# Channel sums of squares as an upper and a lower half, angle steps moved back in VectorE's order, and the last two banks of the output seeded in the middle of the last stage

## The chip, the cores and the metric

The kernel runs on one core of a Trainium2 chip. The metric is the time of one execution on the device in microseconds (us), the median over runs. Engines are named as in the profile: PE is TensorE (matmuls; PEld its weight loads), DVE is VectorE, ACT is ScalarE, POOL is GpSimd, SP is SyncE, which here only issues DMAs. Each engine works through its own instructions in the order in which they are written; between engines there are semaphores, and an instruction that waits on one holds up all that stands behind it on its engine.

## The reference

The program computes one layer of a streaming encoder on 512 rows (tokens) of 1024 channels in float32. What matters here is cut out of it:

```python
def rms_norm(x, g):
    xf = x.astype(jnp.float32)
    y = xf * lax.rsqrt(jnp.mean(xf * xf, axis=-1, keepdims=True) + EPS)
    return (y * g.astype(jnp.float32)).astype(x.dtype)
...
    for l in range(DEPTH):
        h = rms_norm(x, norm_mix_g[l])
        x = x + hybrid_mixer(h, w_in[l], ..., cos, sin)
        h = rms_norm(x, norm_mem_g[l])
        x = x + mem_xattn(h, rms_norm(mem, mem_norm_g[l]), w_mq[l], w_mkv[l], w_mo[l])
        h = rms_norm(x, norm_ffn_g[l])
        x = x + conv_ffn(h, w_up[l], conv_w[l], conv_b[l], w_down[l])
    return rms_norm(x, final_norm_g)
```

So there are four norms of x by rows: before the mixer, before the cross-attention into 256 memory tokens (here "the memory norm"), before the feed-forward part ("the feed-forward norm"), and at the end ("the final norm"). cos and sin come from angles, position times frequency, which have to be reduced by whole turns before ScalarE's sine can take them.

## The kernel before

**Products.** Every weight matrix is read from HBM in "slots" of up to 128x2048 elements into one of two buffers `raw`. ScalarE copies a slot to `wH` (type float32r, the upper part of each number), VectorE subtracts to get `wL` (the lower part): `hi(n)` and `lo(n)` for slot n. The activations stand in the same way as `hH` and `hL`, with channels on the partitions. TensorE then forms each product from three float32r matmuls (upper x upper, upper x lower, lower x upper); a pair of 128x512 tiles over 8 channel blocks is 48 matmuls. Slots alternate between the two buffers, so `hi` and `lo` of the next but one slot can run when TensorE is done with a slot. TensorE enters a slot when `lo_ready` says that its `lo` is done, and DVE's reading of an earlier slot's banks is counted in `taken`.

**Start.** Rows of x arrive in halves; TensorE transposes them (`x_half`); ScalarE makes `hH` from the transposed banks (`h_upper`, in k order, woven with the parts of the first slot, `first_hi`); DVE makes `hL` (`h_lower`) and the lower part of the first slot (`first_lo(0)` to `first_lo(2)`). TensorE's first product needs `first_lo(0)` and `h_lower(0)`. The angles are made on DVE too: four products position x frequency, and `turns_off(0)`, `turns_off(1)`, `turns_off(2)`, each of which takes whole turns off at one scale (four instructions).

**The two norms in the middle.** With channels on the partitions, the sum of squares of a row is a sum over partitions and over 8 channel blocks. `new_x` on ScalarE squares each block of the new x into `sqr`; POOL adds the 8 blocks up in `ssqT` (semaphore `x_acc`). `row_sums` on TensorE then multiplies `ssqT` by a matrix of ones, which sums over the partitions and puts the sum on all of them, in bank 4 (semaphore `n_ms`). ScalarE takes the root (`n_std`), DVE the reciprocal (`norm_row`), and the result `rstd_row` scales the products' columns when DVE reads them out of the banks. `row_sums` is one float32 matmul, which the profile lists as two instructions.

For the memory norm, TensorE's order is: slot N_MK (keys of heads 0 and 1, width 256, 48 matmuls), `row_sums`, slot N_MQ (queries of heads 0 and 1), slot N_MK+2 (keys of heads 2 and 3), `a_scores(0)` (12 matmuls of width 256), slot N_MQ+2 (other queries). ScalarE's order is `hi(N_MQ)`, the upper parts of the keys, the root after `n_ms`, `hi(N_MK+2)`, `query_upper` of head 0, `hi(N_MQ+2)`. DVE's order is `lo(N_MQ)`, the lower parts of the keys, `lo(N_MK+2)`, `norm_row(1)`, `read_T` (two reads of the queries), `query_lower(0)`, `lo(N_MQ+2)`. For the feed-forward norm, `row_sums` stands in `first_up` (L1175) after 36 of the 48 matmuls of the first slot of `w_up`.

**End.** The product with `w_down` is formed from seven smaller products of halves: a stage over pairs (L1204), then 18 "late" steps m (L1216), on ScalarE `late_upper(m)`, on DVE `late_lower(m)`. Late steps 12 to 17 add into banks 0 and 1, which hold the upper 512 columns of rows 0 to 255 (row blocks t = 0 and 1); their last three steps run first for t = 0, then for t = 1. Before that, ScalarE's `seeds` copies x (`res`) into the banks, so that the residual is in the sum. At the end DVE's `added` takes bank minus `uv` into `otok`, ScalarE squares and sums it (`square_of`) and takes the root (`std`), DVE takes the reciprocal and scales with the gain (`scaled`), and the rows go out by DMA.

Of the kernel before, what the change touches and what calls it, by code (L numbers as in the profile page):

```python
# [29 lines left out]
P = 128  # L30
# [115 lines left out]
def hybrid_layer(nc, x, mem, positions, norm_mix_g, w_in, swa_sinks, hg_lb_logits, hg_norm_g, w_branch,  # L146
# [3 lines left out]
    with ctx:  # L150
# [19 lines left out]
        ones = fixed("ones", [P, 8])  # L170
# [39 lines left out]
        assert T + 2048 <= nc.sbuf_usable_end  # L210
# [75 lines left out]
        ssqT = at("ssqT", U[4] + 4 * KIB, [P, S])  # L286
        memtok = at("memtok", U[2], [P, MT, D])
# [333 lines left out]
        def _(pool):  # L621
# [40 lines left out]
            for k in range(2 * KD):  # L662
                pool.wait_ge(x_sq, k + 1)
                if k % KD == 0:
                    if k:
                        pool.wait_ge(n_ms, 1)
                    pool.tensor_copy(ssqT[:, :], sqr[:, :]).then_inc(x_acc, 1)
                else:
                    pool.wait_ge(x_acc, k)
                    pool.tensor_tensor(ssqT[:, :], ssqT[:, :], sqr[:, :], ALU.add).then_inc(x_acc, 1)  # L670

# [5 lines left out]
        def _(pe):  # L677
# [71 lines left out]
            def column_sums(groups, bank, done):  # L749

                for c, tiles in enumerate(groups):
                    for m, a in enumerate(tiles):
                        last = pe.matmul(ps[:, bank, c:c + 1], a, ones[:, 0:1], start=m == 0,
                                         stop=m == len(tiles) - 1)
                last.then_inc(done, 1)


            def row_sums(a, bank, done):

                pe.matmul(ps[:, bank, :], ones[:, 0:1].to_broadcast([P, P]), a, start=True, stop=True).then_inc(done, 1)  # L760
# [354 lines left out]
            pe.wait_ge(x_acc, KD)  # L1115
            row_sums(ssqT[:, :], 4, n_ms)
            pair_T(Slot(N_MQ), hH, hL, ready=x_lo)
# [57 lines left out]
            def first_up(n):  # L1175
# [3 lines left out]
                for ks in (range(KD - 2), range(KD - 2, KD)):  # L1179
# [7 lines left out]
                    if ks[0] == 0:  # L1187
                        pe.wait_ge(x_acc, 2 * KD)
                        row_sums(ssqT[:, :], 4, n_ms)
# [62 lines left out]
        def _(act):  # L1252
# [180 lines left out]

            def new_x(n, c, e, gain, between=None):
# [10 lines left out]
                if e.c:  # L1445
                    act.wait_ge(x_acc, e.n())
# [16 lines left out]
            hi(Slot(N_MQ))  # L1463
            keys_upper(Slot(N_MK), 0)
# [105 lines left out]

            act.wait_ge(n_ms, 2)
# [19 lines left out]
            def square_of(t, c, sem):  # L1591
                q.settle()
                do(junk2[:, :], otok[:, t, S * c:S * c + S], ACT.Square, sem, accum_out=ostat[:, t, c:c + 1])
# [9 lines left out]
            for m in range(STEPS):  # L1603
# [9 lines left out]
                elif m == 5:  # L1613
                    act.wait_ge(d_out, 3)
                    seeds((0, 1), 1, 0)
# [17 lines left out]
            for t in range(2):  # L1633
                act.wait_ge(d_out, 10 + t)
                square_of(t, 1, None)
                q.settle()
                act.wait_ge(o_inv, 6)
                std(t, 1)
# [8 lines left out]
        def _(dve):  # L1647
# [21 lines left out]
            q.sig(dve.memset(ones[:, :], 1.0))  # L1669
# [31 lines left out]
            q.settle()  # L1701
            dve.wait_ge(inv_in, 16)
            for t in range(NT):
                ts(ang[:, t, :], invf[:, :], posf[:, t:t + 1], None, ALU.mult)
            turns_off(0)
# [20 lines left out]
            h_lower(3)  # L1726
            turns_off(1)
            turns_off(2)
            first_lo(2)
            for k in range(4, KD):  # L1730
                h_lower(k)
            lo(Slot(1))
# [600 lines left out]
            for m in range(STEPS):  # L2333
# [14 lines left out]
                elif m == 7:  # L2348
                    dve.wait_ge(d_out, 4)
                    dve.wait_ge(x2_in, 528)  # L2350
                    for t in (2, 3):
                        y = as_res(otok[:, t, S:D])
                        tt(y, res_half(t, 1), y, ALU.subtract, d_out if t == 3 else None)
                elif m == 9:
# [19 lines left out]
            part((0, 1), 0)  # L2374
            for t in range(2):
                dve.wait_ge(d_sum, 9 + t)
                added(t, 0, uv, 1, ALU.subtract, d_out)
# [3 lines left out]
                scaled(t, S * t, D, o_fin)  # L2381
# [39 lines left out]
```

## Time and profile before

| | |
|---|---|
| Runs | 928.58 us median of 3 (928.54, 928.58, 929.57) |
| The profiled execution | 928.34 us, of which 926.5 us are its span (first to last instruction) |
| Granted TensorE clock, mean | 0.998 |
| Busy | PE 915.9 us (99%), DVE 628.0 (68%), ACT 405.2 (44%), POOL 99.4 (11%) |
| Chain that ended last | PE 96%, DVE 2%, DMA, ACT and others 0% each |

The 1.84 us between the profiled execution's time and its span lie before the first and after the last instruction. Busy time is an average over the whole span; the chain says which engine the end waited for at each moment.

### The profile page before, as it was taken

Reading aid. Unit: us, or ns where it says so; the run is one execution under the profiler, and the core shown is the slowest. Engines: PE = TensorE matmul, PEld = TensorE weight load, DVE = VectorE, ACT = ScalarE, POOL = GpSimd, SP = SyncE. Lnnn points to the kernel's source line nnn. Section 1 sums busy time; section 2 is a strip of 40 time slices with the busy share of each in tenths; the row PEclk is TensorE's granted clock in tenths of the full one; section 3 lists DMA queues with packets and bytes.
Section 4 is the critical chain, followed back from the end, with each engine's and each line's share of the span. In section 5 each row is a group of like instructions: output and inputs, shape, how many; then the busy total and the mean of one; then the engine's idle time right before and its main releaser. Section 6 shows DMA issues by size and latency. Waiting matters only on the chain.

```text
span 926.5 us, 11546 instructions
## 1 busy us (share of the span) xinstructions
PE 915.9 (99%) x4494; PEld 762.9 (82%) x4494; DVE 628.0 (68%) x752; ACT 405.2 (44%) x474; POOL 99.4 (11%) x116
## 2 busy tenths in 40 slices
PE   8999999999999999999999999999999999999997
PEld 6888888888888888888888988888888888888886
DVE  5887555554779466666545658678877677777786
ACT  6464211432365542433433646443333443455684
POOL 0024242300241000000021004100000000000002
PEclk9999999999999999999999999999999999999999
DMA  7558899124798827633324224333355533255563
GB/s 221 180 158 234 209 247 253 46 80 114 171 220 191 215 63 198 159 99 100 118 91 137 69 69 137 91 91 91 91 134 141 132 91 91 91 177 204 175 211 131
DMA packets 137477, 132.48 MB, mean 143 GB/s; under 512 B 6650, under 2 KB 115294, under 8 KB 137182
## 3 DMA queue, kind: packets, MB, share of 16 engines
q1 hardware_dynamic: 127438, 108.62, 39.2%
q0 software_dynamic: 9856, 23.07, 11.3%
q8 instruction: 26, 0.43, 0.2%
q10 hardware_dynamic: 144, 0.26, 0.1%
q14 instruction: 13, 0.11, 0.0%
HBM read 122.23 MB, written 25.17 MB: 159 GB/s over the span
## 4 chain that ended last, share of the span: by engine, by line
PE 96%; DVE 2%; DMA 0%; ACT 0%; SPq 0%; issue 0%; DVEq 0%
PE ps L685 74%; PE ps L1204 6%; PE ps L1216 5%; PE ps L1080 5%; PE ps L739 1%; PE ps L823 1%; PE ps L1108 1%; DVE wL L1651 0%; PE ps L921 0%; PE ps L887 0%; DMA invf<-in_consts 0%; PE ps L847 0%; PE ps L942 0%; PE ps L907 0%; DVE cu L1658 0%; PE ps L849 0%
## 5 line engine op out<-in xcount | busy, mean ns | idle before, releaser
L685 PE MATMUL ps<-hH,wH 128*128 128x512 f32 x784 | 307.9, 393 | 2.5 <-DVE wL L1651 2.1
L685 PE MATMUL ps<-hH,wL 128*128 128x512 f32 x784 | 305.2, 389 | 0.0
L685 PE MATMUL ps<-hL,wH 128*128 128x512 f32 x784 | 305.2, 389 | 0.0
L1651 DVE TENSOR_TENSOR wL<-raw,wH 128x2048 fp32r<-128x2048 f32 (+3 forms) x119 | 209.5, 1768 | 63.3 <-ACT wH L1256 63.0
L1256 ACT ACTIVATE wH<-raw 128x2048 fp32r<-128x2048 f32 (+3 forms) x119 | 175.9, 1487 | 143.3 <-PE ps L685 132.1
L685 PEld LDWEIGHTS ps<-hH,wH 128*128 128x128 f32 x784 | 147.2, 188 | 34.9 <-DVE wL L1651 3.5
L685 PEld LDWEIGHTS ps<-hH,wL 128*128 128x128 f32 x784 | 147.2, 188 | 31.0
L685 PEld LDWEIGHTS ps<-hL,wH 128*128 128x128 f32 x784 | 147.2, 188 | 29.9 <-issue 0.2
L1256 ACT ACTIVATE ca<-za,par 128x512 f32<-128x512 f32 x22 | 18.0, 816 | 100.4 <-DVE za L1651 100.4
L1658 DVE SCALAR_TENSOR_TENSOR ca<-za,par,ca 128x512 f32<-128x512 f32 x44 | 33.1, 752 | 25.6 <-ACT ca L1256 23.4
L1658 DVE SCALAR_TENSOR_TENSOR cu<-zu,par,cu 128x512 f32<-128x512 f32 x44 | 33.1, 752 | 25.4 <-ACT cu L1256 23.3
L1256 ACT ACTIVATE gate<-gate 128x512 f32<-128x512 f32 x24 | 15.2, 632 | 72.8 <-DVE gate L1651 72.7
L674 POOL TENSOR_TENSOR g<-otok,gainF 128x512 f32<-128x512 f32 x1 | 5.4, 5419 | 328.3 <-DVE otok L1651 328.3
L1651 DVE TENSOR_TENSOR sL<-pair,sH 128x512 fp32r<-128x512 f32 (+2 forms) x29 | 25.0, 863 | 16.2 <-ACT sH L1256 16.2
L1204 PE MATMUL ps<-wH,sH 128*128 128x512 f32 x88 | 34.4, 390 | 0.2 <-DVE wL L1651 0.2
L1256 ACT ACTIVATE sH<-pair 128x512 fp32r<-128x512 f32 (+2 forms) x29 | 22.2, 765 | 28.1 <-PE ps L1204 19.0
L1204 PE MATMUL ps<-wH,sL 128*128 128x512 f32 x88 | 34.2, 389 | 0.0
L1204 PE MATMUL ps<-wL,sH 128*128 128x512 f32 x88 | 34.2, 389 | 0.0
L1256 ACT ACT_TABLE_LOAD x26 | 33.4, 1283 | 1.2 <-PEq L2411 0.8
L1256 ACT ACTIVATE ca<-ca 128x512 f32<-128x512 f32 x22 | 13.9, 633 | 36.8 <-DVE ca L1658 36.8
L635 POOL DMA_DIRECT2D t<-in_w_down x11 | 6.3, 569 | 192.6 <-PE ps L685 125.7
L1256 ACT ACTIVATE hH<-xT,par 128x512 fp32r<-128x512 f32 x16 | 11.6, 722 | 33.9 <-DVE xT L1651 33.9
(319 smaller groups left out, 1460.7 us busy)
## 6 DMA issues: line engine op xcount, KB each, us to landing
raw<-in_w_in SPq DMA_DIRECT2D x57, 512.0 KB, 4.9
raw<-in_w_up SPq DMA_DIRECT2D x44, 512.0 KB, 4.6
t<-in_w_down POOLq DMA_DIRECT2D x66, 256.0 KB, 5.8
raw<-t SPq DMA_DIRECT2D x11, 768.0 KB, 4.7
raw<-in_w_branch SPq DMA_DIRECT2D x24, 256.0 KB, 4.9
t<-t POOLq DMA_DIRECT2D x22, 256.0 KB, 9.9
raw<-in_w_down SPq DMA_DIRECT2D x10, 512.0 KB, 4.1
raw<-in_w_out SPq DMA_DIRECT2D x8, 512.0 KB, 4.4
```

The lines of the kernel that those rows point to most:

```text
L635: pool.dma_start(t123[a, 1, :], w_down[0, a, 0:S]).then_inc(t_sum, 16)
L674: pool.tensor_tensor(g11[:, :], otok[:, 1, 0:S], gainF[:, 0:S], ALU.mult).then_inc(d_gain, 1)
L685: last = pe.matmul(out_ap, a, b, start=start and k + m == 0, stop=stop and m == 2 and k == len(terms) - 1)
L739: last = pe.transpose(out_ap, in_ap, ident[0:k, 0:k])
L823: last = pe.matmul(o, a, b, start=True, stop=True)
L1080: last = pe.matmul(ps[:, 2 * n.s + e, :], x, y[:, k, :], start=k + m == 0, stop=k == KD - 1 and m == 2)
L1108: last = pe.matmul(ps[:, h ^ 2, :], mV[:, m, P * h:P * h + P], mPT[h % 2][:, m, :], start=m == 0, stop=m == MT - 1)
L1204: last = pe.matmul(ps[:, b + t, :], x, w[s][:, S * q:S * q + S], start=i == 0 and j == 0, stop=i == NP - 1 and j == 2, skip_group_check=True)
L1216: last = pe.matmul(ps[:, b + t, :], x, w[s][:, f], start=False, stop=m % NG == NG - 1 and j == 2, skip_group_check=True)
L1256: q.sig(act.activation(out_ap, in_ap, fn, **kw), sem)
L1651: q.sig(dve.tensor_tensor(out_ap, a, b, op), sem)
L1658: q.sig(dve.scalar_tensor_tensor(out_ap, a, s, b, op0, op1), sem)
```

## The change

It has three parts.

1. **Row sums.** After POOL's last addition of a norm, ScalarE copies `ssqT` to `ssqH` (float32r, `sum_upper`), POOL subtracts to get `ssqL`, and `row_sums` becomes two float32r matmuls, ones x `ssqH` and ones x `ssqL`. `x_acc` counts 9 instead of 8 a norm, the ninth being POOL's subtraction. For the memory norm, `row_sums` moves from ahead of slot N_MQ to the middle of it, between its two tiles. For the feed-forward norm it stays where it was.
2. **Angles.** The four products and `turns_off(0)` go from ahead of `h_lower(0)` to behind `h_lower(3)`, and `turns_off(2)` from ahead of `first_lo(2)` to behind `h_lower(7)`.
3. **Seeds and end.** The seeding of banks 0 and 1 at late step 5 moves from ScalarE (a copy of `res`) to DVE, which writes `res` minus `uv`. At the end the two `added` go away: ScalarE squares from the bank, and DVE's last scaling reads the bank.

The core of the diff (types and places of tiles, and the semaphore counts in `new_x`, are left out):

```diff
             for k in range(2 * KD):
-                pool.wait_ge(x_sq, k + 1)
+                norm = k // KD
+                pool.wait_ge(x_sq, k + norm + 1)
...
+                if k % KD == KD - 1:
+                    pool.wait_ge(x_sq, k + norm + 2)
+                    pool.tensor_tensor(ssqL[:, :], ssqT[:, :], ssqH[:, :].bitcast(F32), ALU.subtract).then_inc(x_acc, 1)
...
-            def row_sums(a, bank, done):
-
-                pe.matmul(ps[:, bank, :], ones[:, 0:1].to_broadcast([P, P]), a, start=True, stop=True).then_inc(done, 1)
+            def row_sums(norm, bank, done):
+                pe.wait_ge(x_acc, (norm + 1) * (KD + 1))
+                for a in (ssqH, ssqL):
+                    last = pe.matmul(ps[:, bank, :], ones[:, 0:1].to_broadcast([P, P]), a[:, :], start=a is ssqH,
+                                     stop=a is ssqL)
+                last.then_inc(done, 1)
...
             pair_T(Slot(N_MK), memH, memL, width=M)
-            pe.wait_ge(x_acc, KD)
-            row_sums(ssqT[:, :], 4, n_ms)
-            pair_T(Slot(N_MQ), hH, hL, ready=x_lo)
+            n = Slot(N_MQ)
+            enter(n)
+            tile_product(n, 0, KD, 256, 0, KD, hH, hL, first_done, ready=x_lo)
+            row_sums(0, 4, n_ms)
+            tile_product(n, 1, KD, 256, 0, KD, hH, hL, slot_done)
...
                     if ks[0] == 0:
-                        pe.wait_ge(x_acc, 2 * KD)
-                        row_sums(ssqT[:, :], 4, n_ms)
+                        row_sums(1, 4, n_ms)
...
+            def sum_upper(norm):
+
+                act.wait_ge(x_acc, norm * (KD + 1) + KD)
+                do(ssqH[:, :], ssqT[:, :], ACT.Copy, x_sq)
...
             hi(Slot(N_MQ))
+            sum_upper(0)
             keys_upper(Slot(N_MK), 0)
...
+            sum_upper(1)
             act.wait_ge(n_ms, 2)
...
-                elif m == 5:
-                    act.wait_ge(d_out, 3)
-                    seeds((0, 1), 1, 0)
...
             for t in range(2):
-                act.wait_ge(d_out, 10 + t)
-                square_of(t, 1, None)
+                act.wait_ge(d_sum, 9 + t)
+                square_of(t, 1, None, ps[:, t, :])
...
-            q.settle()
-            dve.wait_ge(inv_in, 16)
-            for t in range(NT):
-                ts(ang[:, t, :], invf[:, :], posf[:, t:t + 1], None, ALU.mult)
-            turns_off(0)
...
             h_lower(2)
             h_lower(3)
+            q.settle()
+            dve.wait_ge(inv_in, 16)
+            for t in range(NT):
+                ts(ang[:, t, :], invf[:, :], posf[:, t:t + 1], None, ALU.mult)
+            turns_off(0)
             turns_off(1)
-            turns_off(2)
             first_lo(2)
             for k in range(4, KD):
                 h_lower(k)
+            turns_off(2)
...
+                elif m == 5:
+                    dve.wait_ge(x2_in, 528)
+                    dve.wait_ge(d_out, 3)
+                    for t in range(2):
+                        tt(as_res(ps[:, t, :]), res_half(t, 1), as_res(uv[:, t, :]), ALU.subtract, d_seed)
...
+            def last_half(t, sem):
+                stt(otok[:, t, S:D], ps[:, t, :], ostat[:, t, 3:4], gainF[:, S:D], ALU.mult, ALU.mult, sem)
+
             for t in range(2):
-                dve.wait_ge(d_sum, 9 + t)
-                added(t, 0, uv, 1, ALU.subtract, d_out)
                 dve.wait_ge(o_sum, 7 + t)
                 inverse(t)
                 q.settle()
-                scaled(t, S * t, D, o_fin)
+                last_half(t, o_fin if t else None)
+                if t == 0:
+                    scaled(t, 0, S, o_fin)
```

**Where instructions stand now.** At the start, DVE before, from the copy of the positions on (`ang` and `whole` are the angle steps, `hL` is `h_lower`, `wL_55` is `first_lo`):

```order
L1661 COPY posf<-ps 128x4 [waits pos_T,pos_f]
L1655 TENSOR_SCALAR ang<-invf,posf 128x32 [waits inv_in,dve_step]
L1655 TENSOR_SCALAR ang<-invf,posf 128x32 x3
L1654 TENSOR_SCALAR whole_98<-ang 128x128 [waits dve_step]
L1655 TENSOR_SCALAR whole_98<-whole_98 128x128 [waits dve_step]
L1658 SCALAR_TENSOR_TENSOR ang<-whole_98,ang 128x128 [waits dve_step] x2
L1658 SCALAR_TENSOR_TENSOR hL<-ps,par,hH 128x512 [waits h_hi]
L1651 TENSOR_TENSOR wL_55<-raw_51,wH_53 128x512 [waits first_half]
```

and DVE of the change from the same copy on:

```order
L1676 COPY posf<-ps 128x4 [waits pos_T,pos_f]
L1673 SCALAR_TENSOR_TENSOR hL<-ps,par,hH 128x512 [waits h_hi]
L1666 TENSOR_TENSOR wL_55<-raw_51,wH_53 128x512 [waits first_half]
L1673 SCALAR_TENSOR_TENSOR hL<-ps,par,hH 128x512 [waits h_hi]
L1666 TENSOR_TENSOR wL_55<-raw_51,wH_53 128x512 [waits first_half]
L1673 SCALAR_TENSOR_TENSOR hL<-ps,par,hH 128x512 [waits h_hi] x2
L1670 TENSOR_SCALAR ang<-invf,posf 128x32 [waits inv_in,h_ready]
```

The first `hL` and `wL` now stand directly behind the copy; the angle steps come after the fourth `hL`.

At the memory norm, ScalarE of the change from `hi(N_MQ)` to `hi(N_MQ+2)` (`wH_53` and `wH_54` are the two buffers; before, the same rows stood there without the second):

```order
L1266 ACTIVATE wH_53<-raw_51 128x2048 [waits slot_done,raw_in0]
L1266 ACTIVATE ssqH<-ssqT 128x512 [waits x_acc]
L1266 ACTIVATE mkH<-ps 128x256 [waits first_done]
L1266 ACTIVATE mkH<-ps 128x256 [waits slot_done]
L1266 ACT_TABLE_LOAD
L1266 ACTIVATE rstd_row<-ps,eps 128x512 [waits n_ms]
L1266 ACTIVATE wH_54<-raw_52 128x2048 [waits slot_done,raw_in1]
L1266 ACTIVATE mqH<-mq 128x512 [waits taken]
L1266 ACTIVATE wH_53<-raw_51 128x2048 [waits slot_done,raw_in0]
```

The root `rstd_row`, which waits for `n_ms`, stands ahead of `hi(N_MK+2)` as it did; what it waits for has moved on TensorE. There, before, from the end of slot N_MK on:

```order
L685 MATMUL ps<-memH,wL_56 128x256
L760 MATMUL ps<-ssqT,ones 128x512 [waits x_acc]
L685 MATMUL ps<-hH,wH_53 128x512 [waits x_lo,taken,lo_ready]
L685 MATMUL ps<-hL,wH_53 128x512
L685 MATMUL ps<-hH,wL_55 128x512
```

and in the change, from the last block of the first tile of slot N_MQ on (24 matmuls of that tile stand ahead of the row sums):

```order
L691 MATMUL ps<-hH,wH_53 128x512 [waits x_lo]
L691 MATMUL ps<-hL,wH_53 128x512
L691 MATMUL ps<-hH,wL_55 128x512
L767 MATMUL ps<-ssqH,ones 128x512 [waits x_acc]
L767 MATMUL ps<-ssqL,ones 128x512
```

The row sums now stand behind 24 matmuls of the queries, and the first matmul of the queries, with its wait for `lo_ready`, directly behind the keys.

## Rows read from the trace of the kernel before

**Rows 1.** Timeline of PE, first product: start us, duration us, instruction, [idle <- releaser]

```profile
10.75 0.50 PE L685 MATMUL ps<-hH,wH 128*128 128x512 f32 x1 [2.12 <-DVE wL L1651]
```

**Rows 2.** Timeline of DVE at the start

```profile
7.58 0.68 DVE L1655 TENSOR_SCALAR ang<-invf,posf 128x32 f32<-128x32 f32 x4 [0.81 <-DMA invf<-in_consts]
...
9.35 0.74 DVE L1658 SCALAR_TENSOR_TENSOR hL<-ps,par,hH 128x512 fp32r<-128x512 f32 x1
10.01 0.68 DVE L1651 TENSOR_TENSOR wL<-raw,wH 128x512 fp32r<-128x512 f32 x1
...
13.31 0.23 DVE L1654 TENSOR_SCALAR whole<-ang 128x128 f32<-128x128 f32 x1
...
16.02 1.22 DVE L1651 TENSOR_TENSOR wL<-raw,wH 128x1024 fp32r<-128x1024 f32 x1 [0.39 <-ACT wH L1256]
...
22.73 2.29 DVE L1651 TENSOR_TENSOR wL<-raw,wH 128x2048 fp32r<-128x2048 f32 x1 [2.07 <-ACT wH L1256]
```

**Rows 3.** Timeline of ACT at the start

```profile
7.74 0.69 ACT L1256 ACTIVATE hH<-ps,par 128x512 fp32r<-128x512 f32 x1 [5.48 <-PE ps L763]
8.60 0.63 ACT L1256 ACTIVATE wH<-raw 128x512 fp32r<-128x512 f32 x1 [0.17 <-DMA raw<-in_w_in]
9.13 0.67 ACT L1256 ACTIVATE hH<-ps,par 128x512 fp32r<-128x512 f32 x1
```

**Rows 4.** Timeline of PE at the memory norm

```profile
496.37 1.02 PE L760 MATMUL ps<-ssqT,ones 128*128 128x512 f32 x2
...
497.46 0.40 PE L685 MATMUL ps<-hL,wH 128*128 128x512 f32 x1
...
515.33 0.40 PE L685 MATMUL ps<-hH,wH 128*128 128x512 f32 x1
```

**Rows 5.** Pieces of the chain that ended last: start us, us, what

```profile
490.78 5.75 PE ps L685 x48
...
583.82 220.44 PE ps L685 x972
...
875.50 45.14 PE ps L1216 x198
```

**Rows 6.** Timeline of DVE at the memory norm

```profile
494.63 2.29 DVE L1651 TENSOR_TENSOR wL<-raw,wH 128x2048 fp32r<-128x2048 f32 x1 [1.57 <-ACT wH L1256]
...
500.79 2.29 DVE L1651 TENSOR_TENSOR wL<-raw,wH 128x2048 fp32r<-128x2048 f32 x1 [3.20 <-ACT wH L1256]
503.00 3.35 DVE L2125 RECIPROCAL rstd_row<-rstd_row 128x512 f32<-128x512 f32 x1
...
511.53 2.29 DVE L1651 TENSOR_TENSOR wL<-raw,wH 128x2048 fp32r<-128x2048 f32 x1 [1.11 <-ACT wH L1256]
```

**Rows 7.** Timeline of ACT at the memory norm

```profile
498.27 0.69 ACT L1256 ACTIVATE rstd_row<-ps,eps 128x512 f32<-128x512 f32 x1
498.85 1.91 ACT L1256 ACTIVATE wH<-raw 128x2048 fp32r<-128x2048 f32 x1
509.06 0.63 ACT L1256 ACTIVATE mqH<-mq 128x512 fp32r<-128x512 f32 x1 [8.30 <-DVE mq L1651]
```

**Rows 8.** Timeline of POOL, the last two additions of the feed-forward norm

```profile
575.86 1.29 POOL L670 TENSOR_TENSOR ssqT<-ssqT,sqr 128x512 f32<-128x512 f32 x1 [0.80 <-ACT sqr L1256]
579.36 2.88 POOL L670 TENSOR_TENSOR ssqT<-ssqT,sqr 128x512 f32<-128x512 f32 x1 [2.22 <-ACT sqr L1256]
```

**Rows 9.** Timeline of PE at the feed-forward norm

```profile
582.79 1.02 PE L760 MATMUL ps<-ssqT,ones 128*128 128x512 f32 x2
```

**Rows 10.** Timeline of DVE, the lower weights of late step 7

```profile
889.85 1.22 DVE L1651 TENSOR_TENSOR wL<-raw,wH 128x1024 fp32r<-128x1024 f32 x1
```

**Rows 11.** Timeline of DVE and ACT after the last matmul

```profile
920.66 0.69 DVE L1651 TENSOR_TENSOR otok<-ps,uv 128x512 f32<-128x512 f32 x1
921.38 0.63 ACT L1256 ACTIVATE junk<-otok 128x512 f32<-128x512 f32 x1 [2.35 <-DVE otok L1651]
```

**Rows 12.** Stretch table: us, busy us of PE, PEld, DVE, ACT, POOL, granted clock, DMA share, GB/s

```profile
8.00:11.00 3.00, 0.88 (x7) 0.69 (x6) 2.86 (x9) 2.83 (x6) 0.00 (x0) 1.00 0.93 318
```

More of the change, by code:

```diff
@@ L169, in hybrid_layer @@
         ident = fixed("ident", [P, P])
-        ones = fixed("ones", [P, 8])
+        ones = fixed("ones", [P, 8], F32R)
         par = fixed("par", [P, R_ALL])
@@ L209, in hybrid_layer @@
         memst = at("memst", T + 2016, [P, 8])
-        assert T + 2048 <= nc.sbuf_usable_end
+        assert T + 4096 <= nc.sbuf_usable_end
         xtok = at("xtok", U_R, [P, NT, D])
@@ L286, in hybrid_layer @@
         ssqT = at("ssqT", U[4] + 4 * KIB, [P, S])
+        ssqH = at("ssqH", T + 2 * KIB, [P, S], F32R)
+        ssqL = at("ssqL", U[4] + 6 * KIB, [P, S], F32R)
         memtok = at("memtok", U[2], [P, MT, D])
@@ L668, in _ @@
                 else:
-                    pool.wait_ge(x_acc, k)
+                    pool.wait_ge(x_acc, k + norm)
                     pool.tensor_tensor(ssqT[:, :], ssqT[:, :], sqr[:, :], ALU.add).then_inc(x_acc, 1)
+                if k % KD == KD - 1:
+                    pool.wait_ge(x_sq, k + norm + 2)
+                    pool.tensor_tensor(ssqL[:, :], ssqT[:, :], ssqH[:, :].bitcast(F32), ALU.subtract).then_inc(x_acc, 1)
             pool.wait_ge(g_row, 16)
@@ L752, in column_sums @@
                     for m, a in enumerate(tiles):
-                        last = pe.matmul(ps[:, bank, c:c + 1], a, ones[:, 0:1], start=m == 0,
+                        last = pe.matmul(ps[:, bank, c:c + 1], a, ones[:, 0:1].bitcast(F32), start=m == 0,
                                          stop=m == len(tiles) - 1)
                 last.then_inc(done, 1)
-            def row_sums(a, bank, done):
-                pe.matmul(ps[:, bank, :], ones[:, 0:1].to_broadcast([P, P]), a, start=True, stop=True).then_inc(done, 1)
+            def row_sums(norm, bank, done):
[4 more added lines that the diff above has]
+                last.then_inc(done, 1)
             def x_tile(t, k):
@@ L1445, in new_x @@
                 if e.c:
-                    act.wait_ge(x_acc, e.n())
+                    act.wait_ge(x_acc, e.n() + e.n() // KD)
                 do(sqr[:, :], t, ACT.Square, x_sq)
@@ L1589, in _, with square_of @@
                 down_weights(i)
-            def square_of(t, c, sem):
+            def square_of(t, c, sem, src=None):
                 q.settle()
-                do(junk2[:, :], otok[:, t, S * c:S * c + S], ACT.Square, sem, accum_out=ostat[:, t, c:c + 1])
+                do(junk2[:, :], otok[:, t, S * c:S * c + S] if src is None else src, ACT.Square, sem,
+                   accum_out=ostat[:, t, c:c + 1])
             def std(t, c):
@@ L1666, in lo @@
                 tt(wL[n.s][:, 0:width], raw[n.s][:, 0:width], wH[n.s][:, 0:width].bitcast(F32), ALU.subtract, lo_ready)
-            q.sig(dve.memset(ones[:, :], 1.0))
+            q.sig(dve.memset(ones[:, :].bitcast(F32), 1.0))
             q.sig(dve.memset(restart[:, :], 1.0))
```

## The prediction

> **What bounds the kernel now.** I read the page's chain first: TensorE makes up 96% of it, and in the middle it is one unbroken run of matmuls, for example 972 in 220.44 us, 0.227 us each [rows 5]. So a part of this change counts only by what it does to TensorE: fewer passes, an earlier start, an earlier end, or a new wait. Then I read the timelines at the four places that the diff touches.
>
> At the start TensorE's first product waits 2.12 us for VectorE [rows 1]; the reader is to see that VectorE itself was waiting for a DMA and then made angles (7.58 to 9.35) while ScalarE's first `hH` was done at 8.43 [rows 2, 3]. At the memory norm TensorE doesn't wait: the row sums start at 496.37, the second matmul of the queries at 497.46, so the row sums cost 1.09 less one matmul, 0.86 us [rows 4]. At the end VectorE takes 0.69 us for `added` before ScalarE can square [rows 11].
>
> **Angles.** Without them VectorE can make the first `hL` from 8.43 on. `first_lo(0)` then waits for ScalarE's `wH`, ready at 8.60 + 0.63 = 9.23 [rows 3], and starts at 9.26 instead of 10.01 [rows 2]; the `hL` ahead of it, 0.74 long from 8.46, is no later. The next `hL` needs `hH` at 9.80 [rows 3] and comes at 9.86 instead of 10.61. Everything behind keeps its distance: gain **0.75**. The moved work has cover: two `turns_off` took from 13.31 to 16.02 - 0.39, so 1.16 each, and products with `turns_off(0)` 1.77 [rows 2]. In the change 1.77 + 1.16 run from about 12.5 to 15.5, and `first_lo(2)` couldn't start before 16.0 anyway, since it waits for ScalarE. The other 1.16 fits into the 2.07 us that VectorE waits ahead of slot 1 [rows 2]. Without that cover the gain would shrink by at most 1.16 and turn into a small loss.
>
> **Memory norm, TensorE.** Two float32r passes should cost 2 x 0.227 = 0.45; no row shows ones as weights in this type, so the bounds are 0.45 (the 972) and 0.86 (as before); I take 0.45, since it is the type of the 972. But the old row sums were cover: `lo(N_MQ)` ends at 494.63 + 2.29 = 496.92 [rows 6], 0.55 after TensorE arrives at 496.37. Now TensorE waits there until 496.98 (the hop of 0.06 and the 0.10 by which a first matmul after a wait is longer than the 0.40 of others are those of the first product, [rows 1, 2, 4]). So the queries' first tile runs from 496.98 to 496.98 + 0.10 + 24 x 0.227 = 502.52, the row sums to 502.97, and their result is written 0.16 later (1.02 listed less 0.86 of pace, [rows 4]): 503.13. POOL's subtraction is ready long before: ScalarE copies at 494.6 to 495.2, and even at 2.88 [rows 8] it ends near 498.1.
>
> **Memory norm, the chain behind `n_ms`.** The result used to be there near 497.4 and now comes at 503.13. Queued behind ScalarE's root are `hi(N_MK+2)`, `query_upper` and `hi(N_MQ+2)`; behind that, on VectorE, `lo(N_MK+2)`, the reciprocal, the two reads, and `lo(N_MQ+2)`, which TensorE needs. Step by step: root starts at 503.17; `hi` 0.58 later (498.27 to 498.85) for 1.91 [rows 7]; `lo` 0.03 later, at 505.69; reciprocal 2.21 after that (500.79 to 503.00), at 507.90, for 3.35 [rows 6]; two reads, 0.69 each by the like of [rows 11], to 512.63; `query_upper` 0.04 later, 0.63 less the overlap of 0.11 that root and `hi` show, to 513.19; `hi(N_MQ+2)` 1.91, to 515.10; `lo(N_MQ+2)` 0.03 later for 2.29, to 517.42; hop 0.06: **517.48**. TensorE's own work from 502.97 is 5.44 for the second tile, 5.75 for 48 key matmuls [rows 5], and 12 x 0.12 = 1.44 for `a_scores(0)`: it arrives at 515.60 and waits 1.88. It began that slot at 515.33 before [rows 4], and now begins at 517.48: loss **2.15**, or 2.25 with the slower first matmul. On the way it just gets what it needs: `lo(N_MK+2)` at 507.98 for 508.41, `query_lower(0)` near 514.0 for 514.16. Behind that, head 0's softmax has VectorE later by 3.6 (511.53 before, 515.13 now) and TensorE by 2.2; the next thing late would be head 1's scores, about 1 us away.
>
> **Feed-forward norm.** TensorE is at the row sums at 582.79 [rows 9], and POOL's last addition ends at 579.36 + 2.88 = 582.24 [rows 8], just in time. Now ScalarE's copy (0.63, as `mqH`, [rows 7]) and POOL's subtraction (1.29 where alone, [rows 8]) come between. Hops from POOL are in no row; the bounds are 0.03 (ScalarE to VectorE) and a few tenths, I take 0.07 three times: 582.24 + 0.63 + 1.29 + 0.21 = 584.37, a wait of 1.58; with 0.10 for the first matmul and 0.45 instead of 0.86, loss **1.27**. Root, reciprocal and the first reads shift with it. The subtraction's price is the doubt: additions of one form took 1.29 and 2.88 us, the long one begun during a VectorE subtraction from SBUF [rows 8]. The Trainium skill, "SBUF — State Buffer", section "Who interferes with whom", says that a GpSimd instruction that reads SBUF and a VectorE instruction with two SBUF inputs exclude each other for a whole instruction, whichever came first. VectorE has nothing of that kind at 583, so by that rule it is 1.29 and the sum is as below; by the long row it would be 2.88 and the sum 1.6 more.
>
> **Late stage and end.** Step 5 gets two VectorE instructions of about 0.69 [rows 11]: 1.38 more. The tightest step behind is 7: its lower weights end at 889.85 + 1.22 = 891.07 [rows 10], and TensorE gets there after 78 of the late matmuls, 875.50 + 78 x 0.228 = 893.28 [rows 5]. 2.2 us of slack less 1.38 hide it; without them it would cost up to 1.38. ScalarE's two copies go at no gain: it isn't waited for there. At the end ScalarE squares from the bank at 920.66 instead of 921.38: gain **0.72** [rows 11]. The added half-row scaling of t = 0 lies inside the 15 matmuls (3.4 us) of t = 1.
>
> **Sum.** -0.75 + 2.25 + 1.27 - 0.72 = +2.05, say **+2.0 us**. On the profiled execution that is 928.34 + 2.0 = 930.3; the runs' median is 0.24 above that execution, so I forecast **930.6 us**. A measurement of this kernel tells about 0.2% (1.86 us) from no change, and the forecast lies only just above that.
>
> **The rivals.**
> - *The query chain keeps up.* If the work from `n_ms` to `lo(N_MQ+2)` took under 12.6 us (TensorE's 5.44 + 5.75 + 1.44) instead of 14.3, the wait of 1.88 and its 0.10 would go: 2.05 - 1.98 = +0.1, 928.7, not slower. For it: slot times here are tight and some starts overlap. Against it: 1.7 us are missing, and the long items (3.35 reciprocal, 1.91, 2.29) are measured and stand in one line on in-order engines. 0.13.
> - *The feed-forward wait is small.* If POOL's addition really ends earlier than listed (at 1.29 instead of 2.88), the wait vanishes: about +0.4, 929.0. For it: POOL's spans are rough. Against it: it was begun beside VectorE's `lo`. 0.12.
> - *More waits.* VectorE's late step misses TensorE (up to +1.4), the subtraction takes 2.88 (+1.6), or TensorE runs at its lower clock after a wait: at 1.2 instead of 2.4 GHz one tile of 24 matmuls would cost some 5.4 more. Against the last: after a stretch with only 0.88 of 3 us busy the granted clock stayed 1.00, the higher level [rows 12]. The Trainium skill ("TensorE: Matmul & The Clock Gate", section "Why this matters for your kernels") warns that idle gaps drop the clock to half; these two gaps are shorter than the 2.12 of [rows 1]. 932 to 936. 0.11.
> - *It does what it looks like:* both row sums 0.41 cheaper, no new wait: -0.75 - 0.72 - 0.82 = -2.3, 926.3. Against it: both waits above must be absent together. 0.04.
>
> **How the numbers follow.** My forecast has 0.60, with its own range 929.8 to 931.4 (hops, the 0.45 to 0.86 of the passes, overlaps of starts). Of it about 0.42 lies above 930.44, where 0.2% begins, and 0.18 below. Same: 0.18 + 0.13 + 0.12 = 0.43; slower: 0.42 + 0.11 = 0.53; faster: 0.04. The range goes from the second rival's 929.0 to 931.8, which leaves out the first rival, the gains and the largest losses.
>
> **What would show it.** First product matmul near 10.0 instead of 10.75. A PE wait of about 1.9 us on VectorE's `wL` at the second query slot, and of about 0.5 at the first. A PE wait of about 1.6 us on POOL at the feed-forward row sums. Row sums listed as two matmuls 0.23 apart. Between the last matmul and the square, no `added`; the tail 0.7 shorter. I am wrong if TensorE shows no wait at the query slot, if POOL's subtraction isn't 1.3, or if the clock falls.

## The result, and the profile after

The changed kernel takes **930.46 us** (median of 20 runs, 929.94 to 933.01); the kernel before, run beside it, 928.66 (20 runs, 928.10 to 930.14). The ratio is 1.0018, with a 95% interval of 1.0012 to 1.0024: 1.8 us slower, just inside what counts as no change. The forecast was 930.6 within 929.0 to 931.8. The profiled execution took 930.50 us with a span of 928.7, so 2.16 us more than the one before.

Where the time went is read from the chain of work that ended last, at stretches that do the same matmuls in both kernels. Of before, two pieces that were not shown yet (start, duration, what):

```profile
26.50 10.92 PE ps L685 x48
...
527.87 0.87 PE ps L739 x8
```

and of the changed kernel the same two, and those that answer to [rows 4, 5, 9]:

```profile
25.92 10.92 PE ps L691 x48
...
502.13 0.48 PE ps L767 x2
...
529.54 0.87 PE ps L745 x8
...
586.70 220.45 PE ps L691 x972
...
878.41 45.14 PE ps L1226 x198
```

The reader subtracts the starts. TensorE is 0.58 us early after the start (25.92 for 26.50), 1.67 late behind the memory norm (529.54 for 527.87), so that norm cost 2.25; 2.88 late behind the feed-forward row sums (586.70 for 583.82), another 1.21; 2.91 late at the last 198 matmuls. The end gives 0.75 back, as the tail below shows: -0.58 + 2.25 + 1.21 + 0.03 - 0.75 = +2.16.

The timeline of the changed kernel at the start (start, duration, instruction, idle time before it and who ended it):

```profile
7.59 0.66 PE L772 MATMUL ps<-ident,xtok 128*128 128x128 f32 x4 [0.73 <-DMA xtok<-in_x]
8.74 0.75 DVE L1673 SCALAR_TENSOR_TENSOR hL<-ps,par,hH 128x512 fp32r<-128x512 f32 x1 [2.19 <-ACT hH L1266]
9.41 0.68 DVE L1666 TENSOR_TENSOR wL<-raw,wH 128x512 fp32r<-128x512 f32 x1
10.15 0.50 PE L691 MATMUL ps<-hH,wH 128*128 128x512 f32 x1 [1.23 <-DVE wL L1666]
...
22.17 2.29 DVE L1666 TENSOR_TENSOR wL<-raw,wH 128x2048 fp32r<-128x2048 f32 x1 [0.89 <-ACT wH L1266]
```

VectorE now waits for ScalarE and not for angles [rows 2], and the moved turns are hidden: ahead of slot 1 it still waits 0.89 us for ScalarE's weights.

At the memory norm:

```profile
494.62 2.87 POOL L676 TENSOR_TENSOR ssqL<-ssqT,ssqH 128x512 fp32r<-128x512 f32 x1 [0.98 <-ACT ssqH L1266]
496.40 0.50 PE L691 MATMUL ps<-hH,wH 128*128 128x512 f32 x1 [0.44 <-DVE wL L1666]
502.64 0.69 ACT L1266 ACTIVATE rstd_row<-ps,eps 128x512 f32<-128x512 f32 x1 [4.96 <-PE ps L767]
503.23 1.91 ACT L1266 ACTIVATE wH<-raw 128x2048 fp32r<-128x2048 f32 x1
505.17 2.29 DVE L1666 TENSOR_TENSOR wL<-raw,wH 128x2048 fp32r<-128x2048 f32 x1 [8.16 <-ACT wH L1266]
507.38 3.35 DVE L2140 RECIPROCAL rstd_row<-rstd_row 128x512 f32<-128x512 f32 x1
510.76 1.29 DVE L1666 TENSOR_TENSOR mq<-ps,rstd_row 128x512 f32<-128x512 f32 x2
512.62 1.90 ACT L1266 ACTIVATE wH<-raw 128x2048 fp32r<-128x2048 f32 x1
514.54 2.29 DVE L1666 TENSOR_TENSOR wL<-raw,wH 128x2048 fp32r<-128x2048 f32 x1 [1.11 <-ACT wH L1266]
514.99 0.28 PE L691 MATMUL ps<-mkH,mqL 128*128 128x256 f32 x1
516.89 0.50 PE L691 MATMUL ps<-hH,wH 128*128 128x512 f32 x1 [1.63 <-DVE wL L1666]
```

This is the chain of the prediction: root, `hi(N_MK+2)`, `lo(N_MK+2)`, reciprocal, two reads, `query_upper` (its line is left out), `hi(N_MQ+2)`, `lo(N_MQ+2)`. TensorE is done with `a_scores(0)` (the line at 514.99) and waits 1.63 us at the second query slot. At the feed-forward norm:

```profile
581.03 2.88 POOL L673 TENSOR_TENSOR ssqT<-ssqT,sqr 128x512 f32<-128x512 f32 x1 [2.21 <-ACT sqr L1266]
583.94 0.63 ACT L1266 ACTIVATE ssqH<-ssqT 128x512 fp32r<-128x512 f32 x1 [2.99 <-POOL ssqT L673]
584.65 1.26 POOL L676 TENSOR_TENSOR ssqL<-ssqT,ssqH 128x512 fp32r<-128x512 f32 x1 [0.74 <-ACT ssqH L1266]
585.97 0.50 PE L767 MATMUL ps<-ssqH,ones 128*128 128x512 f32 x1 [1.33 <-POOL ssqL L676]
```

And at the end ScalarE squares right from the bank, where before `added` stood between [rows 11]. Of before, the last scaling:

```profile
922.66 0.75 DVE L1658 SCALAR_TENSOR_TENSOR otok<-otok,ostat,gainF 128x512 f32<-128x512 f32 x1
```

and of the changed kernel the square and the last scaling:

```profile
923.57 0.60 ACT L1266 ACTIVATE junk<-ps 128x512 f32<-128x512 f32 x1 [2.38 <-PE ps L1226]
924.82 0.75 DVE L1673 SCALAR_TENSOR_TENSOR otok<-ps,ostat,gainF 128x512 f32<-128x512 f32 x1
```

The last scaling starts 2.16 us later than before (924.82 for 922.66), with TensorE 2.91 late: 0.75 gained.

### The profile page after: what moved, and what is told of

The parts are those of the page before. It is cut to its first block, busy times and chain, and to the rows that moved or that the text cites. A ratio compares the mean times of both kernels' runs of the same rounds, so it can differ in the third digit from the quotient of the medians.

```text
span 928.7 us, 11550 instructions
## 1 busy us (share of the span) xinstructions
PE 915.8 (99%) x4494; PEld 762.7 (82%) x4494; DVE 627.5 (68%) x753; ACT 405.4 (44%) x474; POOL 103.6 (11%) x118
## 4 chain that ended last, share of the span: by engine, by line
PE 91%; DVE 4%; ACT 2%; issue 1%; DMA 0%; POOL 0%; SPq 0%; DVEq 0%
PE ps L691 69%; PE ps L1214 6%; PE ps L1226 5%; PE ps L1089 5%; DVE wL L1666 1%; PE ps L745 1%; ACT wH L1266 1%; PE ps L832 1%; DVE hL L1673 1%; PE ps L1117 1%; DVE xT L1666 1%; DMA xtok<-in_x 0%; PE ps L930 0%; PE ps L896 0%; PE ps L856 0%
```

## The experiments

Twelve kernels ran, in sets on the same chip as runs of the kernel before. All times in us; the last column is the 95% interval of the ratio to before.

| kernel | median (runs) | lowest to highest | before, median (runs) | ratio |
|---|---|---|---|---|
| e1, angles alone | 927.81 (11) | 927.39 to 928.29 | 928.73 (28) | 0.9976 to 0.9994 |
| e2, end alone | 927.69 (11) | 927.46 to 929.50 | 928.73 (28) | 0.9982 to 1.0000 |
| e3, row sums alone | 932.55 (6) | 931.68 to 933.39 | 928.73 (28) | 1.0024 to 1.0049 |
| e4, root behind the weights | 928.57 (11) | 928.33 to 928.77 | 928.73 (28) | 0.9987 to 1.0005 |
| e5, feed-forward sums late | 933.42 (5) | 931.33 to 933.61 | 929.34 (21) | 1.0029 to 1.0056 |
| e6, both moves | 930.99 (11) | 929.56 to 931.30 | 929.34 (21) | 1.0009 to 1.0027 |
| e7, subtraction twice | 932.75 (5) | 931.53 to 933.41 | 929.34 (21) | 1.0025 to 1.0052 |
| e9, two passes ahead | 929.53 (11) | 929.13 to 929.90 | 929.34 (21) | 0.9998 to 1.0016 |
| e10, weights ahead | 926.83 (11) | 926.73 to 927.76 | 928.74 (27) | 0.9973 to 0.9991 |
| e11, start and end | 926.96 (11) | 926.50 to 927.22 | 928.74 (27) | 0.9969 to 0.9987 |
| e13, start filled | 928.46 (11) | 927.73 to 928.83 | 928.74 (27) | 0.9985 to 1.0003 |
| e12, best parts | 926.73 (8) | 926.29 to 927.38 | 929.24 (12) | 0.9963 to 0.9984 |

One thing has to be known to read it. The times of the kernel before fall into two groups with nothing between them: in the set of 28 runs, 17 lie from 928.20 to 928.90 and 11 from 929.54 to 930.13. How many of each fall into a set moves its median (928.66 to 929.34). e13 is on what makes them; the lower groups of before have medians of 928.35 to 928.58, and where a difference is taken below, it is to that of the same set.

**The three parts apart: e1, e2, e3.** e1 is the kernel before with part 2 of the change, e2 with the edits of the end, e3 with part 1. Of e1:

```diff
-            for t in range(NT):
-                ts(ang[:, t, :], invf[:, :], posf[:, t:t + 1], None, ALU.mult)
-            turns_off(0)
...
             h_lower(3)
...
+            for t in range(NT):
+                ts(ang[:, t, :], invf[:, :], posf[:, t:t + 1], None, ALU.mult)
+            turns_off(0)
             turns_off(1)
-            turns_off(2)
             first_lo(2)
             for k in range(4, KD):
                 h_lower(k)
+            turns_off(2)
```

> The kernel before with the angle steps alone moved. If the start's term stands alone: 0.58 to 0.75 us less than before (0.58 is what TensorE showed in the whole change, 0.75 what was predicted). First product matmul near 10.15, and no new TensorE wait up to the second slots. Rival, the moved turns come out on VectorE's path: the gain is below 0.3 us, with a longer TensorE wait ahead of slot 1.

e1 measured 0.62 us under the lower group of before, and none of its 11 times lies above 928.29. The rival is out: TensorE shows no new wait on VectorE, and its wait ahead of the first product is 1.23 us as in the change. The first product was expected near 10.15 and stands at 10.62 in the profile: in that execution, one of e1's two longest (928.25), the last rows of x landed late.

> The kernel before with the seeds in the last banks and the new end alone. If the end's term stands alone: 0.72 to 0.75 us less than before, ScalarE's square right behind the last matmul of a bank, and no new TensorE wait in the late stage. Rival, the two subtractions in late step 5 cost TensorE something: a TensorE wait on VectorE in steps 6 to 8, and a gain below 0.5 us.

e2's edit is the part of the change's diff on `square_of`, late step 5 and `last_half`. The median of its 8 lower times is 927.68, 0.75 under that of before's lower group (928.43); the other 3 of 11 lie at 928.95 to 929.50. No late step shows a TensorE wait that before hasn't.

> The change's row sums in two passes alone, with start and end as before. If the terms add up: 2.25 + 1.21 = 3.5 us more than before, with TensorE waits of 0.44 and 1.63 at the queries' first and second slot and of 1.33 at the feed-forward row sums. Rival, the waits depend on the start's shift: less than 3.0 us.

e3's edit is the part of the diff on `ssqH`, `ssqL` and `row_sums`. Its times too form two groups, 931.68 to 931.92 and 933.18 to 933.39: the lower one is 3.45 us above before's, as the terms add up (3.46). The waits at the queries' two slots (0.44 and 1.63) and at the feed-forward row sums (1.33) are there.

**What the clock does to the start: e3's profile and e13.** e3's profiled execution belongs to the upper group. TensorE's timeline at the first product:

```profile
10.97 0.50 PE L691 MATMUL ps<-hH,wH 128*128 128x512 f32 x1 [2.15 <-DVE wL L1668]
11.31 0.40 PE L691 MATMUL ps<-hL,wH 128*128 128x512 f32 x1
...
11.84 0.63 PE L691 MATMUL ps<-hH,wH 128*128 128x512 f32 x1
```

and its stretch table (columns as in [rows 12]):

```profile
8.00:11.00 3.00, 0.85 (x9) 0.66 (x7) 2.86 (x11) 3.00 (x6) 0.00 (x0) 1.00 1.00 326
11.00:13.00 2.00, 2.00 (x6) 1.37 (x7) 2.00 (x4) 1.89 (x4) 0.00 (x0) 0.67 1.08 369
13.00:15.00 2.00, 2.00 (x6) 1.63 (x6) 1.79 (x7) 1.89 (x5) 0.00 (x0) 0.50 1.11 287
```

The column to look at is the third from the end, the granted clock. After a wait of 2.15 us it fell to 0.50, the lower of the two levels (1.2 GHz), and a matmul took 0.63 instead of 0.40 us. In the profile before, after a wait of 2.12 and a stretch with nearly the same busy time (0.88 of 3 us), it stayed at 1.00 [rows 1, 12]. From the first product to the 48 matmuls at 26.50 before took 15.75 us; e3 took 27.71 - 10.97 = 16.74, so the fall cost 1.0 us. The first product itself came 0.22 later (10.97 for 10.75); together that is 1.2 us, the distance of the two groups (over the 88 executions of before in these sets, 49 in the lower groups have a median of 928.46 and 39 in the upper ones of 929.70). e13 tests that with six more matmuls that nobody reads (the profile lists each as two), put in front of the wait:

```diff
             x_half(0)
-            busy(3)
+            busy(9)
```

> The kernel before, with six more of the matmuls that keep TensorE busy at the start and whose result nobody reads, so that its wait ahead of the first product is about 0.9 us instead of 2.12. If the upper group of the kernel before's times (929.4 to 930.2, beside 928.1 to 928.9) is executions in which the granted clock falls at the start: no times in the upper group, the lower group as before, 928.1 to 928.9. Rival, the groups come from somewhere else: some 4 of 10 times stay above 929.3.

TensorE's timeline in e13:

```profile
8.15 2.17 PE L768 MATMUL ps<-restart 128*128 128x128 f32 x18
11.14 0.50 PE L685 MATMUL ps<-hH,wH 128*128 128x512 f32 x1 [0.82 <-DVE wL L1651]
```

The first product isn't earlier, but the wait is 0.82, and all 11 times lie at 928.83 or below: the upper group is gone, where 11 of 27 runs of before beside it were in it. So the wait at the start makes the two groups. That it does so through the clock, e3's profile shows for one execution; no execution of before's upper group was profiled. But each execution's mean granted clock is on record: in the mean it is 0.99886 over the 49 lower times of before and 0.99754 over the 39 upper ones. This 0.0013 of a span of 927 us is 1.2 us, again the distance of the groups. (Single values scatter by 0.001, as they hold the end too, where TensorE has no more work.)

**The chain at the memory norm: e4 and e9.**

```diff
             keys_upper(Slot(N_MK), 0)
+            hi(Slot(N_MK + 2))
             act.wait_ge(n_ms, 1)
             do(rstd_row[:, :], ps[:, 4, :], ACT.Sqrt, n_std, scale=1.0 / D, bias=eps[:, 0:1])
-            hi(Slot(N_MK + 2))
```

> The changed kernel with ScalarE's upper weights of the second key slot ahead of the memory norm's root instead of behind it. If it is the chain behind the row sums that makes TensorE wait 1.63 us at the second query slot: the chain is 1.9 us shorter, the wait goes, the loss at the memory norm falls from 2.25 to between 0.2 and 0.6, and the whole is between 0.3 us less and 0.4 us more than before. Rival, it is the place of the row sums between the tiles or their banks: the wait stays and the whole is +1.8 to +2.2 us.

e4's chain:

```profile
26.05 10.92 PE ps L691 x48
...
502.27 0.47 PE ps L767 x2
502.74 25.04 PE ps L691 x144
527.78 0.87 PE ps L745 x8
```

The 144 matmuls from the second query tile on, through the second query slot, are one unbroken piece: the wait is gone, with the row sums still where the change has them. The norm cost (527.78 - 26.05) - (527.87 - 26.50) = 0.36 us instead of 2.25, and the median fell by 1.89 against the change. What is left is the wait at the first query slot and its slower first matmuls, less what the shorter passes save. e9 leaves ScalarE's order as it is and takes the two passes back to where the one pass stood:

```diff
-            n = Slot(N_MQ)
-            enter(n)
-            tile_product(n, 0, KD, 256, 0, KD, hH, hL, first_done, ready=x_lo)
             row_sums(0, 4, n_ms)
-            tile_product(n, 1, KD, 256, 0, KD, hH, hL, slot_done)
+            pair_T(Slot(N_MQ), hH, hL, ready=x_lo)
```

> The changed kernel with the memory norm's two passes ahead of the queries' slot, where the one long pass stood. POOL's lower part is there at 497.5, so TensorE waits about 1.1 us for it instead of 0.44 for the weights, but the chain to the second query slot starts 4.5 us earlier: if it is the late result that costs the 1.63 us, that wait goes, the loss at the memory norm is about 0.9 instead of 2.25, and the whole is 1.3 us less than the change. Rival, it is the extra work on ScalarE and POOL that makes the chain late: the 1.63 us stay, and the whole is as long as the change or longer.

e9's timeline:

```profile
494.87 2.85 POOL L676 TENSOR_TENSOR ssqL<-ssqT,ssqH 128x512 fp32r<-128x512 f32 x1 [0.98 <-ACT ssqH L1263]
...
497.77 0.49 PE L767 MATMUL ps<-ssqH,ones 128*128 128x512 f32 x1 [1.56 <-POOL ssqL L676]
```

and the piece of its chain behind them:

```profile
498.49 30.47 PE ps L691 x168
```

From the row sums on, 168 matmuls run unbroken through both query slots. So the 1.63 us at the second query slot went, with all the extra work still on ScalarE and POOL, so it was the late result and not that work. TensorE waits 1.56 for POOL instead of the expected 1.1 (the expectation forgot that it arrives earlier by the gain of the start), so the time fell by 0.93 and not 1.3.

**The feed-forward norm: e7, e5, e6, e10.** e7 lengthens the suspect:

```diff
                     pool.wait_ge(x_sq, k + norm + 2)
+                    pool.tensor_tensor(sqr[:, :], ssqT[:, :], ssqH[:, :].bitcast(F32), ALU.subtract)
                     pool.tensor_tensor(ssqL[:, :], ssqT[:, :], ssqH[:, :].bitcast(F32), ALU.subtract).then_inc(x_acc, 1)
```

> The changed kernel with POOL's subtraction done twice at both norms, the first time into a tile that nobody reads any more; the output is the same. If POOL's subtraction is on the path at the feed-forward norm and hidden behind the first tile at the memory norm: 1.3 us more than the change, the TensorE wait on POOL 2.6 instead of 1.33, and the waits at the queries' slots as before. Rival, POOL's listed spans are rough and something else ends the wait: no change at the feed-forward norm. Second rival, the memory norm has no slack either: 2.6 us or more.

e7's timeline:

```profile
584.25 1.26 POOL L676 TENSOR_TENSOR sqr<-ssqT,ssqH 128x512 f32<-128x512 f32 x1 [0.74 <-ACT ssqH L1267]
585.47 1.26 POOL L677 TENSOR_TENSOR ssqL<-ssqT,ssqH 128x512 fp32r<-128x512 f32 x1
586.78 0.79 PE L768 MATMUL ps<-ssqH,ones 128*128 128x512 f32 x1 [2.56 <-POOL ssqL L677]
587.38 0.63 PE L768 MATMUL ps<-ssqL,ones 128*128 128x512 f32 x1
```

The wait grew by 1.23, one subtraction, and the waits of the memory norm did not change (1.6 at the second query slot): POOL is on the path here and not there. The median rose by 2.3 and not 1.3, since the clock fell again: the stretch table of e7, whose profile is of the median execution, shows 0.50 behind the wait. Two of the five times are 931.53 and 931.83, at a mean granted clock of 0.999, where the other three have 0.997: those two rose by 1.1 and 1.4.

```profile
587.00:589.00 2.00, 2.00 (x5) 1.60 (x6) 0.24 (x1) 0.69 (x1) 0.00 (x0) 0.50 0.15 36
```

e5 moves the row sums instead to where POOL is done:

```diff
-                    if ks[0] == 0:
-                        row_sums(1, 4, n_ms)
+                row_sums(1, 4, n_ms) if ks[0] else None
```

> The changed kernel with the feed-forward norm's row sums 12 matmuls (2.7 us) later, at the end of the first slot of the feed-forward network instead of ahead of its last two parts. If TensorE waits there only because POOL's lower part comes too late: the wait of 1.33 us goes, the loss of 1.21 turns into a gain of about 0.4 (two short passes for the long one), and the whole is 1.6 us less than the change. Rival, root and reciprocal are needed so early that the wait comes back as one on VectorE behind the slot: the whole stays within 0.5 us of the change.

The rival's mechanism came true, but not its size: it allowed 0.5 us, and the kernel is 3.0 us slower than the change. TensorE no longer waits for POOL, but e5's timeline shows

```profile
588.79 3.35 DVE L2139 RECIPROCAL rstd_row<-rstd_row 128x512 f32<-128x512 f32 x1 [5.80 <-ACT rstd_row L1265]
...
599.04 2.29 DVE L1665 TENSOR_TENSOR wL<-raw,wH 128x2048 fp32r<-128x2048 f32 x1
...
601.46 0.49 PE L691 MATMUL ps<-hH,wH 128*128 128x512 f32 x1 [2.51 <-DVE wL L1665]
```

and its stretch table the clock after it:

```profile
602.00:604.00 2.00, 2.00 (x8) 1.62 (x7) 1.16 (x2) 0.78 (x1) 0.00 (x0) 0.74 0.57 165
604.00:605.00 1.00, 1.00 (x3) 0.77 (x3) 0.95 (x2) 0.62 (x2) 0.00 (x0) 0.50 1.13 341
```

The lower weights of the third feed-forward slot stand on VectorE behind the reciprocal and the whole gating of the first slot, some 13.4 us behind the row sums. In the change TensorE's 60 matmuls between (13.6 us) just cover that. With the row sums 12 matmuls later only 48 are left, and the wait of 1.33 comes back as 2.51. The rest is the clock: the 912 matmuls from there take 208.67 us, where at the pace of the change (220.45 / 972) they would take 206.8. One of the five times, 931.33, has a mean granted clock of 0.999 (the others 0.997 and 0.998) and is only 0.9 above the change.

> The changed kernel with both moves: ScalarE's upper weights ahead of the memory norm's root, and the feed-forward row sums at the end of the slot. If the two losses are independent, it is the sum of the two gains against the change, 1.9 + 1.6 = 3.5 us, so about 1.7 us less than before. Rival, they share cover: less than 2.5 us against the change.

The 1.7 us below before did not come, since e5's gain doesn't exist: e6 puts e4 and e5 together and shows the same 2.51 at that slot. It takes 2.4 us more than e4, and 2.4 less than e5, so each move keeps its sign beside the other. e4's move had gained 1.9 without e5's, so that the sizes add up exactly is not shown. e10 then takes the third slot's weights out of the line (the calls that made them behind the gating go; the diff is to e6):

```diff
             do(rstd_row[:, :], ps[:, 4, :], ACT.Sqrt, n_std, scale=1.0 / D, bias=eps[:, 0:1])
+            hi(Slot(N_UP + 2))
...
                 up_read(n, 1)
+                if early is not None:
+                    early()
                 conv(n, 1, tile)
...
+                    if i + k == 0:
+                        ffn(n, i, k, lambda: None, lambda: lo(n + 2))
```

> The kernel of the run before with both moves, and in it the third feed-forward slot's weights out of the line behind the reciprocal: ScalarE makes the upper ones right behind the root, VectorE the lower ones ahead of the second gating steps. If what the feed-forward norm costs is the way from the row sums to those lower weights, and TensorE's wait on POOL only covered it: the wait of 2.51 us there goes, and with it the stretch at half the granted clock; the whole is about 4 us less than that run, 1.5 to 1.9 less than the kernel before. Rival, the reads of the banks end the wait and not the weights: a wait of over 1 us stays, now on the reads.

e10's timeline, and its chain:

```profile
586.39 1.91 ACT L1265 ACTIVATE wH<-raw 128x2048 fp32r<-128x2048 f32 x1
...
593.54 2.28 DVE L1666 TENSOR_TENSOR wL<-raw,wH 128x2048 fp32r<-128x2048 f32 x1
```

```profile
527.48 0.87 PE ps L745 x8
...
585.30 0.47 PE ps L767 x2
585.77 217.68 PE ps L691 x960
```

960 matmuls follow the row sums without a break. The weights are ready at 595.8 instead of 601.3 in e5, the clock stays at 1.00, and the time is 4.2 us under e6, 1.7 under the lower group of before. The two passes now cost 0.47 for the 0.86 of the one pass and nothing else.

**The parts that gain: e11 and e12.** e11 is e1 and e2 together.

> The kernel before with the angle steps and the end alone, row sums as before. If the terms add up: 0.58 + 0.75 = 1.3 us less than the lower group of the kernel before's times, so 927.0 to 927.2, and no times above 928, since TensorE's wait at the start is 1.2 us there. Rival, the start's term is worth little on the chip: above 927.7.

926.96, 1.55 under the lower group of before (expected 1.3), and no time above 927.22: the upper group is gone here too.

> Angles and end of the change, the memory norm's row sums as before in one pass, and at the feed-forward norm two passes at the end of the first slot with the third slot's weights out of the line. If each of the terms stands alone: the run with start and end alone (926.96) less 0.4 for the shorter passes, 926.4 to 926.7, faster than before by 2.0 us or more. Rival, the two passes' gain is eaten by the extra work on ScalarE and POOL: 926.9 or more.

e12, with the memory norm as before and e10's feed-forward norm, has a median of 926.73, 0.23 below e11 in another set; its range of 926.29 to 927.38 covers e11's and e10's medians. That it is faster than before is plain: all 8 times lie below the lowest of before beside them (928.17). But the 2.0 us hold only against the mixed median of before, and against its lower group (928.35) it is 1.6; that e12 beats e11 is not shown.

## Why the prediction was right, and where it was off

*Time and sign.* 930.6 was forecast, 930.46 measured; the sum of +2.05 stands against +2.16 in the profiled execution and +1.8 between the medians. That it would lie at the limit of what can be told from no change was right as well. On which side of that limit it would fall it had the wrong way round: it gave slower 0.53 and the same 0.43, and the measured 1.80 us lie just under 0.2% of 928.66, which is 1.86. That is luck either way, since the ratio hangs on how many of the upper group the median of before holds: beside e1 to e4 it was 928.73, beside e5 to e9 929.34.

*Start, -0.75.* One profile shows 0.58, and the step that was off there is the assumption that ScalarE's first `hH` would be done at 8.43 again: it comes from the last rows of x, whose DMA landed later (TensorE's transposes began at 7.59). That moment differs from execution to execution. The 48 matmuls that stand at 26.50 before begin, in the ten profiles with the angles moved (the change, e1, e4, e5, e6, e7, e9, e10, e11, e12), at 25.92, 26.36, 26.05, 26.12, 25.61, 25.48, 26.17, 25.73, 25.83 and 26.43, 25.97 in the mean; in the three without it whose clock did not fall (before, e2, e13) at 26.50, 26.69 and 26.91, 26.70 in the mean. Their distance of 0.73 agrees with 0.75, though three profiles are few, and 0.58 lies within the scatter. What the prediction lacked is a second gain of this part: the shorter wait (1.23 for 2.12) does away with the upper group of times.

*Memory norm, +2.25.* Measured 2.25. The chain behind `n_ms` to `lo(N_MQ+2)` took 14.2 us against the 14.3 that was added up, and the second query slot began 20.49 us behind the first matmul of the queries (516.89 - 496.40), where the prediction has 20.50 (517.48 - 496.98). That the listed wait is 1.63 and not 1.88 is mostly a matter of counting: the profile counts from the listed end of the last matmul ahead of it (514.99 + 0.28), the prediction from where the next one could have started (514.99 + 0.12), and so counted the wait is 1.78. e4 and e9 show each that it is the late result that costs it: a shorter chain or an earlier result, and it goes.

*Feed-forward norm, +1.27.* Measured 1.21, with POOL's subtraction at 1.26 for 1.29 and hops of 0.02 to 0.07 for the three times 0.07. By the Trainium skill, "SBUF — State Buffer", section "Who interferes with whom", the price hung on whether VectorE reads two SBUF operands at that time. The trace agrees at both norms: 1.26 us beside an idle VectorE, 2.87 at the memory norm, where `lo(N_MQ)` was running from 494.05.

*Passes, 0.45 each norm.* Measured 0.48, with the two matmuls 0.24 us apart, so ones as weights in float32r run at the pace of the 972.

*End, -0.72, and the late stage at nothing.* Measured 0.75, and no new wait in the late steps.

*The rivals.* The query chain didn't keep up, as was argued. "The feed-forward wait is small" did not come true: ScalarE's copy, which waits for POOL's last addition, began at 583.94, right behind its listed end (581.03 + 2.88). The rival's price of +0.4 was not tested. e5 takes the wait away in another way, by later row sums, and there the time rose, because the same lateness comes out at the third slot's weights. The prediction said that root, reciprocal and the first reads would shift with the row sums, but not what else stood in line behind them. For the forecast this made no difference, since there TensorE was held up as long as the chain was. The fall of the clock did not happen in the change's profile. Two of its 20 executions, 932.26 and 933.01, lie well above the other 18 (929.94 to 931.03); what held them up is open. A fall was also priced too high, at some 5.4 us for a tile of 24 matmuls: those that the profiles show cost 1.0 to 1.8 us. The argument against it, that 2.12 us of waiting had not brought it down, was thinner than it looked: in e3 a wait of 2.15 did, and, as the upper group's mean clock and e13 say, so did the wait of the kernel before in some 4 of 10 of its executions.

## What to carry to other kernels

Before moving the producer of a norm's statistics on the bounding engine, follow the result through every in-order queue that waits for it, and to all that stands behind in those queues; here weights for a later product stood there, at both norms, and what counted was the time from the sums to those weights, not the wait that the trace showed at the sums. Where such a chain is late, move the work that doesn't need the statistics ahead of it (e4, e10), rather than the sums. And a wait that brings TensorE's clock down in some executions, here 2.12 to 2.56 us, can be filled where it can't be shortened: e13 did that, and its median (928.46) is that of before's lower group (928.51 in that set), with the upper group gone.

## What the runs showed of the hardware that was not expected

- The granted clock fell from 1.00 to 0.50 after single TensorE waits of 2.15 (e3), 2.51 (e5 and e6) and 2.56 us (e7), and stayed at 1.00 after waits of 2.12 (before) and 1.63 (the change). The price was 1.0 us in e3, 1.8 in e5 (208.67 - 206.8) and 1.4 in e7 (0.93 on the 972 matmuls, 0.49 on the row sums). The Trainium skill, "TensorE: Matmul & The Clock Gate", section "Why this matters for your kernels", warns that an idle gap between bursts of matmuls brings the clock to half. These rows agree in that, but the gaps that did it here are shorter than those the page warns of, and the measurement decides.
- With a wait that sometimes brings the clock down and sometimes doesn't, one kernel's times fall into two groups, here some 1.2 us apart. A median then depends on how many of each a set holds, and a change of 0.1% can be missed or made up by it.
- Moments that hang on a DMA at the start moved by 0.8 us between profiles (the last transposes of x began at 7.30 before, at 8.06 in e1), more than the start's term.
